# Cached keys turned in place, the first expert's inputs picked by a product, and the second layer's output product slot by slot

## The chip, the cores and the metric

One core of one Trainium2 chip runs the whole program. The metric is the device time in microseconds (us) from launch to end, the median of several runs. Every number is 32-bit float. TensorE (PE) multiplies, VectorE (DVE) and ScalarE (ACT) do elementwise work, GpSimd (POOL) and SyncE (SP) here only start transfers. Engines meet by semaphores: a counter that one instruction raises and another waits for.

## The reference, cut to what matters

A two-layer decoder step for 256 prompt tokens (one sequence) and 64 sample tokens (8 sequences of 8), width 1024, all with the same weights.

```
# layer 0: retention heads and block-sparse attention with a key cache
q, k, v, ... = split(rmsnorm(h) @ w_in_even)
k_past = cache_k[page_table[b]]              # sample sequence b: 16 pages of 128 keys, 8 heads of 64
gate   = q . mean(k_past, per 256 keys)      # the top 3 of 8 blocks are kept
o      = softmax(q . k / 8, kept and own keys) @ v
h      = h + concat(retention, o) @ w_out_even
h      = h + moe(rmsnorm(h))
# layer 1: Mamba-2 mixer
h = h + mamba(rmsnorm(h)) @ w_out_odd        # 2048 x 1024
h = h + moe(rmsnorm(h))
# moe: 4 groups of 4 experts, each token goes to 2 of the 16
moe(x) = sum over the two experts e of gate_e * (silu(x @ w_gate[e]) * (x @ w_up[e])) @ w_down[e]
```

## The kernel before

Weights and cached pages pass through `ring`, six slots of 128 x 4096 floats (2 MB each). `hT` holds the residual and `xnT` the normed input, both with channels on partitions and the 320 tokens along the row. PSUM is eight banks of 128 x 512; `four` is banks 0 to 3. Each engine's stream is written out by hand, and runs in that order.

**Attention (`attention_pe`, `attention_act`, `attention_dve`).** Eight turns, b = 0 to 7. Turn b does the retention and the prompt attention of head b, the scores of sample sequence b against its 2048 cached keys, and the values of sequence b-1. A key unit is two pages (128 x 1024 floats); a sequence has eight. SP loads units into four buffers in slot 3 (`k_unit`), a unit each time one is turned, and DVE turns each by 32 x 32 blocks into `kT`, slots 4 and 5 (`turn_keys`, L797). There is one `kT`, so turning for b+1 waits until the scores of b are done (`s_done`). The scores are 128 small products into `four` (L897) and wait, among others, for all eight units turned (`kt_turned`), for DVE's mask of the own scores (L1070) and for DVE's copy of the outputs of b-2 (`sm_out`, L1115). On DVE a turn runs: `ret.scale` (L608, waits for the head's decay table `dmat`), `ret.out` of the head before (L624 to L628), keys 0 and 1, `ret.update` half 0, a maximum, key 2, a maximum, `ret.update` half 1, `ret.spread` (L597), `offsets` (L1077 to L1095), keys 3 and 4, `prompt.mask`, keys 5 and 6, `prompt.probs` (L744), `normalise` (L1108), key 7, `own_mask`, `outputs`. On PE it runs: retention scores and states half 0, scores, prompt outputs of the head before (waits for `ret.out`), retention outputs (they end in `ret_o`), `turn_probs` part 0 (L922), states half 1 (L551), `values` part 0 (L937), `turn_probs` part 1, retention sums (L580), prompt scores (L697, L698), `values` part 1, prompt turn (L706), own scores, turn of the outputs. POOL loads the value pages and, behind the first two quarters of a turn, the next `dmat` (L675); the first of those waits for the first quarter used in `values`. Once in two turns SP also stores and reloads the retention state between two key units; it waits for the store to end before the reload.

**Output product, layer 0 (`even_out_pe`).** W_out is in slots 3, 4, 5; eight output chunks c through banks 0 to 3, each followed by the router's part of the chunk before (`route_part_pe`: squares' sum into bank 7, logits into bank 6).

**Routing and experts.** `route_dve` picks two experts for each token and computes the row (`slot_i`) of each in `x_slots`, a table in HBM with room for 64 (layer 0) or 96 (layer 1) tokens per expert. ACT writes the normed tokens, tokens on partitions, to `xn_tok` (L1264). POOL scatters those rows to `x_slots` by six indirect transfers (L1688, `rows_moved`); ACT loads expert e's rows back (`load_x`, L1556); PE turns them (`turn_x`, L1484); ACT and DVE copy them to `x_in`. DVE writes the largest count to `route_i` (step `FULL`, L1340), on which each engine branches; `few_pe`, `few_act`, `few_dve` are the branch for counts that fit. The expert loop on PE: `gate_up` of e for the first strip of 32 tokens (L1498), turn of the hidden values of e-1, `turn_x` of e+1, `down` of e-1 (L1518), and the other strips of `gate_up` of e. Layer 0 has two strips, layer 1 three. Expert e uses slots 0 to 2 or 3 to 5 by its parity: gate, up, down, 2 MB each. SP loads gate and up of e+2 when `gate_up` of e is done, down when `down` is.

**Output product, layer 1 (`odd_out_pe`, L2428).** W_out is in slots 0 to 3, its input `y_cat` in slots 4 and 5. Chunks 0 to 3 go through banks 0 to 3 over all four slots (order 0, 2, 3, 1), then chunks 4 to 7. The router's parts go between. Only when all eight chunks are done (`odd_out` at 8) does SP load the first two experts of layer 1 (L1754).

Of the kernel before, what the change touches and what calls it, by code (L numbers as in the profile page):

```python
# [19 lines left out]
P = 128  # L20
# [105 lines left out]
def build(nc, d):  # L126

    with ExitStack() as ctx:
# [135 lines left out]
        def route_rows_act(act, own, l):  # L264
# [7 lines left out]
            own.step_to(act.copy(route_rows[32:33, 0:NT], bank[7][32:33, 0:NT]), sem("norm_root"), k + 1)  # L272
# [6 lines left out]

        def route_part_pe(pe, l, c):  # L280
# [4 lines left out]
            mm = pe.matmul(bank[6][0:20, 0:NT], wr[:, l, c, :], xnT[:, c, 0:NT], start=(c == 0), stop=(c == KC - 1))  # L285
            if c == KC - 1:
                mm.then_inc(sem("routed"), 1)

        def norm_part_pe(pe, k, i):
# [3 lines left out]
            for j in range(c.start, c.stop):  # L293
                mm = pe.matmul(bank[7][:, cols], ones[:, :], sq[:, j, cols], start=(j == 0), stop=(j == KC - 1))
# [489 lines left out]
        kT_of = kT.rearrange("p (g c i) -> p g c i", g=N_PAGES, c=16)  # L784
        probs = part(0, 2, PAST_LEN, of=ring[:, 2, :])
        W_OUT_SLOTS = (3, 4, 5)
# [5 lines left out]
        def turn_keys(dve, b, u):  # L792

            i = UNITS * b + u
            dve.wait_ge(sem(f"k{u % 4}_loaded"), 32 * (i // 4 + 1))
            wait_pos(dve, "s_done", b)
            dve.transpose(kT[:, 1024 * u:1024 * u + 1024], k_unit[u % 4]).then_inc(sem("kt_turned"), 1)  # L797

        def first_keys_dve(dve):
            for u in range(UNITS):  # L800
                dve.wait_ge(sem("proj_done"), 13 if u < 4 else 18)
# [40 lines left out]
        def keys_sp(sp):  # L842
            for i in range(UNITS * DEC_BATCH):
                if i < 4:
                    sp.wait_ge(sem("proj_done"), 10)
                else:
                    sp.wait_ge(sem("kt_turned"), i - 3)
                if i == 8:
                    sp.wait_ge(sem("turned"), 4)
                    load_state(sp, 0)  # L850
                if i % 16 == 6 and i > 16:
                    store_state(sp, i // 16 - 1)
                page_loads(sp, "cache_k", k_unit[i % 4].rearrange("p (k n) -> p k n", k=2), 2 * i, f"k{i % 4}_loaded")
                if i % 16 == 6 and i > 16:
                    load_state(sp, i // 16)
# [1732 lines left out]
```

## Time and profile before

| | us |
|---|---|
| Median of 3 runs (1652.84 to 1665.17) | 1663.73 |
| Profiled execution, its own time | 1656.64 |
| Its span, first to last instruction | 1654.5 |
| PE busy, of the span | 1397.8 |
| DVE busy | 612.2 |

Stretches of the span: input projection to 198, attention 200 to 476, output product 476 to 539, routing 539 to 566, experts of layer 0 566 to about 840, Mamba mixer to 1216, output product 1216 to 1295, routing to 1332, experts 1332 to about 1620, end. An engine with much busy time isn't for that the one that sets the end: within a stretch the last wait to end does, so the views of waits and of order in time count for more than the sums.

### The profile page before, as it was taken

The page shows a single profiled execution, that of the slowest core. Times are in us where ns is not written, and L with a number is a line of the kernel's source. Part 1 is how long each engine was busy: PE and PEld are TensorE (multiplying, and loading weights), DVE is VectorE, ACT ScalarE, POOL GpSimd, SP SyncE. Part 2 cuts the span into 40 slices and gives each one's busy share as a digit, 9 for nine tenths or more (in the row PEclk, how much of TensorE's full clock was granted, in tenths as well). Part 3 has the DMA queues.
Part 4 walks back from the last instruction along what each step waited for, and adds up shares of the span by engine and source line. Part 5 has one row for each costly group of instructions (what it writes and reads, how often), then busy time and mean ns, then how long its engine had stood idle before and what let it go on. Part 6 is the DMA issues. An engine that isn't in the chain of part 4 may idle for free. (4 is left out here: it accounts for less than half of the span.)

```text
span 1654.5 us, 33201 instructions
## 1 busy us (share of the span) xinstructions
PE 1397.8 (84%) x13741; PEld 917.3 (55%) x13741; DVE 612.2 (37%) x1458; ACT 368.3 (22%) x956; POOL 111.2 (7%) x187
## 2 busy tenths in 40 slices
PE   5999878878889486777839999999889479999995
PEld 3434546546556354454526666666566246666674
DVE  3325157676511210011124787778810301111112
ACT  1011234545420200000012344433210111110011
POOL 0001102332210100000020000000000100000001
PEclk9999967787889699889969999999889779999997
DMA  9367348897870699999992355555330779999983
GB/s 312 142 238 261 122 130 271 277 331 265 310 248 2 240 383 388 396 394 388 354 270 66 106 159 170 174 165 157 123 98 0 283 251 397 394 382 385 392 313 116
DMA packets 198630, 407.73 MB, mean 246 GB/s; under 512 B 14632, under 2 KB 101401, under 8 KB 198425
## 3 DMA queue, kind: packets, MB, share of 16 engines
q1 hardware_dynamic: 163760, 333.21, 55.8%
q0 software_dynamic: 14880, 48.98, 8.9%
q10 hardware_dynamic: 19836, 23.36, 4.8%
q8 instruction: 112, 1.84, 0.5%
q14 instruction: 42, 0.34, 0.1%
HBM read 363.86 MB, written 41.64 MB: 245 GB/s over the span
## 5 line engine op out<-in xcount | busy, mean ns | idle before, releaser
L1498 PE MATMUL four<-ring,arena 128*32 128x256 f32 x4096 | 259.4, 409 | 70.3 <-issue 68.7
L1498 PEld LDWEIGHTS four<-ring,arena 128*32 128x32 f32 x4096 | 165.0, 118 | 156.3 <-issue 105.1
L2029 PE MATMUL four<-xnT,ring 128*128 128x320 f32 x768 | 215.9, 435 | 0.0
L2029 PEld LDWEIGHTS four<-xnT,ring 128*128 128x128 f32 x768 | 142.5, 190 | 62.0 <-issue 8.0
L1518 PE MATMUL bank<-ring,arena 128*32 128x256 f32 x2560 | 144.8, 380 | 5.1 <-issue 2.7
L1621 DVE TENSOR_TENSOR arena<-arena,four 128x128 f32<-128x128 f32 x64 | 18.5, 289 | 321.6 <-ACT arena L1564 321.6
L1518 PEld LDWEIGHTS bank<-ring,arena 128*32 128x32 f32 x2560 | 96.5, 110 | 43.4 <-issue 9.6
L1564 ACT ACTIVATE arena<-four 128x128 f32<-128x128 f32 x64 | 17.8, 278 | 335.6 <-PE four L1498 335.6
L797 DVE STREAM_TRANSPOSE ring<-ring 128x1024 f32<-128x1024 f32 x64 | 76.3, 1225 | 37.4 <-PE four L897 15.4
L839 POOL DMA_DIRECT2D ring<-in_cache_v x128 | 69.0, 539 | 221.5 <-issue 195.1
L374 PE MATMUL four<-ring,xnT 128*128 128x512 f32 x160 | 72.9, 612 | 0.0
L2428 PE MATMUL four<-ring 128*128 128x320 f32 x256 | 69.9, 434 | 0.0
L1484 PE MATMUL four<-ident,arena 64*128 64x64 f32 (+1 forms) x256 | 25.7, 244 | 44.4 <-DMA arena<-x_slots 44.4
L1631 DVE COPY arena<-bank 128x256 f32<-128x256 f32 x40 | 17.0, 425 | 119.0 <-PE bank L1518 119.0
L2428 PEld LDWEIGHTS four<-ring 128*128 128x128 f32 x256 | 48.3, 190 | 21.2 <-issue 1.6
L1498 PE MATMUL bank<-ring,arena 128*32 128x256 f32 x1024 | 58.6, 379 | 0.0
L1166 PE MATMUL four<-catT,ring 128*128 128x320 f32 x192 | 53.6, 436 | 0.5 <-DVE catT L1115 0.5
L374 PEld LDWEIGHTS four<-ring,xnT 128*128 128x128 f32 x160 | 30.8, 196 | 39.5 <-issue 39.2
L1484 PEld LDWEIGHTS four<-ident,arena 64*128 64x128 f32 (+1 forms) x256 | 21.9, 145 | 48.4 <-issue 48.4
L1498 PEld LDWEIGHTS bank<-ring,arena 128*32 128x32 f32 x1024 | 39.9, 110 | 15.4
L2322 DVE SCALAR_TENSOR_TENSOR arena<-arena,cos 128x256 f32<-128x256 f32 x96 | 46.5, 485 | 3.4
L1166 PEld LDWEIGHTS four<-catT,ring 128*128 128x128 f32 x192 | 35.9, 190 | 18.0 <-DVE hT L1177 2.1
(413 smaller groups left out, 1873.0 us busy)
## 6 DMA issues: line engine op xcount, KB each, us to landing
ring<-in_w_expert_down SPq DMA_DIRECT2D x32, 2048.0 KB, 13.0
ring<-in_w_expert_gate SPq DMA_DIRECT2D x32, 2048.0 KB, 13.8
ring<-in_w_expert_up SPq DMA_DIRECT2D x32, 2048.0 KB, 19.1
ring<-in_cache_k SPq DMA_DIRECT2D x128, 256.0 KB, 4.5
ring<-in_cache_v POOLq DMA_DIRECT2D x128, 256.0 KB, 5.9
ring<-in_w_in_even SPq DMA_DIRECT2D x9, 2048.0 KB, 15.7
ring<-in_w_in_odd SPq DMA_DIRECT2D x16, 1024.0 KB, 10.0
ring<-in_w_in_odd SPq DMA_DIRECT2D x16, 512.0 KB, 10.8
```

Of the source, the lines that this page charges most:

```text
L374: mm = pe.matmul(b[:, :], xnT[:, k, P * t:P * t + P], slot_k[n % N_SLOTS][:, k, :], start=(k == 0), stop=(k == KC - 1))
L797: dve.transpose(kT[:, 1024 * u:1024 * u + 1024], k_unit[u % 4]).then_inc(sem("kt_turned"), 1)
L839: eng.dma_start(dst[:, k, :], d[cache][0][bass.ds(page, 1)].rearrange("a s h e -> s (a h e)"))\
L1166: mm = pe.matmul(bank[c % 4][:, 0:NT], slot_f[W_OUT_SLOTS[k // 4]][:, k % 4, P * c:P * c + P], catT[:, k, :], start=(k == 0), stop=(k == 11))
L1484: mm = pe.transpose(bank[half][:, cap * c:cap * c + cap], x_rows[0:cap, par, P * (4 * half + c):P * (4 * half + c) + P], ident[0:cap, 0:cap])
L1498: mm = pe.matmul(bank[2 + s][pair_rows(p), 0:256].rearrange("p (q n) -> p q n", q=2), x_in[par][:, k, 32 * s:32 * s + 32], w[:, :, k, P * ...
L1518: mm = pe.matmul(bank[6 + n % 2][pair_rows(c), 0:256], hid_t[:, s, 32 * f:32 * f + 32], slot_f[3 * par + 2][:, f, 256 * c:256 * c + 256], ...
L1564: act.activation(sil_s[:, s, :], bank[2 + s][:, 0:P], ACT.Silu).then_inc(sem("sil_done"), 1)
L1621: dve.tensor_tensor(hid_s[e % 2][:, s, :], sil_s[:, s, :], bank[2 + s][:, P:2 * P], ALU.mult).then_inc(sem("hid_done"), 1)
L2029: mm = pe.matmul(bank[c % 3][:, 0:NT], w[:, k, P * (c % 4):P * (c % 4) + P], xnT[:, k, 0:NT], start=(k == 0), stop=(k == KC - 1))
L2322: own(dve.scalar_tensor_tensor(out=acc_p, in0=r[:, k:k + SEQ], scalar=w, in1=acc_p, op0=ALU.mult, op1=ALU.add))
L2428: mm = pe.matmul(bank[c % 4][:, 0:NT], slot_f[s][:, k, P * c:P * c + P], y_cat[:, 4 * s + k, :], start=(s == 0 and k == 0), stop=(s == 1 a ...
```

## The change

Three things, in one diff.

*Attention.* Slots 3, 4 and 5 become three half-sequence blocks used in rotation: half h of sequence b lies in block (2b + h) mod 3. A unit is loaded to its place and DVE turns it onto itself. So the first half of b+1 can be loaded and turned while the scores of b run; its second half goes where the first half of b was, and loads when the scores of b are done. SP loads half a sequence at a time. The score products read two blocks in the order of their slots, and ACT puts halves back in order when it takes them. On PE, retention sums go ahead of states half 1, prompt scores ahead of `turn_probs` part 1, the turn of the outputs ahead of the own scores. On DVE, keys 0 to 3 go ahead of `ret.update`, `prompt.mask` ahead of `offsets`, key 4 behind it, and keys 5, 6, 7 behind `normalise`.

*First expert.* Its rows aren't fetched from `x_slots`: DVE compares each token's place in expert 0 with the numbers 0 to 127 (one more small product makes them), which gives `picked`, tokens by places, of zeros and ones; `pick_x` multiplies `xn_tok` by it. The scatter stays, for the other experts.

*Output product of layer 1.* Slot by slot over all eight chunks and all eight banks; the router's sums and logits of this layer move to banks 0 and 1. SP loads expert pieces into slots as they come free: gate 0, down 0, gate 1 after the first, second and third slot, the last three at the end.

```diff
-        k_unit = [ring[:, 3, 1024 * i:1024 * i + 1024] for i in range(4)]
-        kT = ring[:, 4:6, :].rearrange("p s n -> p (s n)")
+        def half_block(b, half):
+            return (2 * b + half) % K_BLOCKS                  # K_BLOCKS = 3
+        def key_unit(b, u):
+            at = 1024 * (u % 4)
+            return k_blocks[:, half_block(b, u // 4), at:at + 1024]
...
-            wait_pos(dve, "s_done", b)
-            dve.transpose(kT[:, 1024 * u:1024 * u + 1024], k_unit[u % 4]).then_inc(sem("kt_turned"), 1)
+            dve.wait_ge(sem(name), n * (b + 1))
+            dve.transpose(key_unit(b, u), key_unit(b, u)).then_inc(sem("kt_turned"), 1)
...
+            for b in range(DEC_BATCH):                         # keys_sp
+                sp.wait_ge(sem("s_done"), b + 1)
+                if b + 1 < DEC_BATCH:
+                    load(b + 1, 4, 5, 6, 7)
+                if b + 2 < DEC_BATCH:
+                    sp.wait_ge(sem("kt_turned"), UNITS * (b + 1) + 4)
+                    load(b + 2, 0, 1, 2, 3)
+                if b % 2 == 1 and b + 1 < DEC_BATCH:
+                    store_state(sp, b // 2)
+                    load_state(sp, b // 2 + 1)
...
                 ret.outputs(b)                                 # attention_pe
                 if last:
                     turn_probs(b - 1, 0)
+                ret.sums(b)
                 ret.states(b, 1)
                 if last:
                     values(b - 1, 0)
-                    turn_probs(b - 1, 1)
-                ret.sums(b)
                 prompt.scores(b)
                 if last:
+                    turn_probs(b - 1, 1)
                     values(b - 1, 1)
...
-                keys(b + 1, 0, 1)                              # attention_dve
+                keys(b + 1, 0, 1, 2, 3)
                 ret.update(b, 0)
                 maxima(b, 0)
-                keys(b + 1, 2)
                 maxima(b, 1)
                 ret.update(b, 1)
                 if b + 1 < HEADS:
                     ret.spread(b + 1)
+                prompt.mask(b)
                 offsets(b)
-                keys(b + 1, 3, 4)
-                prompt.mask(b)
-                keys(b + 1, 5, 6)
+                keys(b + 1, 4)
                 prompt.probs(b)
                 if last:
                     normalise(b - 1)
-                keys(b + 1, 7)
+                keys(b + 1, 5, 6, 7)
...
+            pe.matmul(bank[2][:, 0:P], ones[:, :], earlier[:, :], start=True, stop=True)     # route_pe
+            step(dve.tensor_scalar(rem, place[:, :, 0:1], -1.0, None, ALU.add))              # route_dve
+            for t in range(3):
+                own(dve.tensor_scalar(picked[:, t, 0:CAP[l]], bank[2][:, 0:CAP[l]], rem[:, t, :], None, ALU.is_equal))
...
+            def pick_x():
+                for half in range(2):
+                    for c in range(4):
+                        at = P * (4 * half + c)
+                        for t, n in TILES:
+                            mm = pe.matmul(bank[half][:, cap * c:cap * c + cap], xn_tok[0:n, t, at:at + P], picked[0:n, t, 0:cap],
+                                           start=(t == 0), stop=(t == 2))
+                    mm.then_inc(sem("xs_turned"), 1)
-            turn_x(0, 0)
+            pick_x()
...
-            for c0 in (0, 4):                                  # odd_out_pe
-                for s in (0, 2, 3, 1):
+            for i, s in enumerate((0, 2, 3, 1)):
+                slot_loaded(pe, s, 18 if s == 3 else 19)
+                for c in range(KC):
+                    for k in range(4):
+                        mm = pe.matmul(bank[c][:, 0:NT], slot_f[s][:, k, P * c:P * c + P], y_cat[:, 4 * s + k, :],
+                                       start=(i == 0 and k == 0), stop=(i == 3 and k == 3))
...
-            sp.wait_ge(sem("odd_out"), KC)
-            for e in range(2):
-                for q in range(3):
-                    expert_piece(sp, 1, e, e, q)
+            for n, e, q in ((1, 0, 0), (2, 0, 2), (3, 1, 0), (3 + KC, 0, 1)):
+                sp.wait_ge(sem("odd_out"), n)
+                expert_piece(sp, 1, e, e, q)
+            for q in (1, 2):
+                expert_piece(sp, 1, 1, 1, q)
```

## Rows read from the trace of the kernel before

**Rows 1.** Page, part 2: DMA busy tenths in 40 slices of 41.4 us.

```profile
DMA  9367348897870699999992355555330779999983
```

**Rows 2.** Busy time in stretches: us, PE, PEld, DVE, ACT, POOL (instructions), clock, DMA, GB/s.

```profile
276.40:307.60 31.20, 28.24 (x357) 19.13 (x353) 22.02 (x42) 15.29 (x52) 9.17 (x17) 0.73 0.83 282
...
700.00:800.00 100.00, 78.91 (x1200) 51.08 (x1199) 10.27 (x29) 7.53 (x23) 0.00 (x0) 0.89 1.02 392
...
1400.00:1500.00 100.00, 91.94 (x1601) 65.63 (x1594) 14.46 (x37) 10.21 (x30) 0.00 (x0) 1.00 1.03 392
```

**Rows 3.** Waits of PE, 200 to 476 us: total, times, longest.

```profile
PE bank L706 <- DVE arena L744: 24.1, 8, 7.9
...
PE four L897 <- DVE catT L1115: 6.1, 3, 2.1
```

**Rows 4.** Waits of DVE in the same stretch.

```profile
DVE arena L608 <- issue: 15.6, 6, 4.1
...
DVE ring L797 <- DMA ring<-in_cache_k: 11.8, 6, 3.6
```

**Rows 5.** Page, part 5: the turning of a key unit on DVE.

```profile
L797 DVE STREAM_TRANSPOSE ring<-ring 128x1024 f32<-128x1024 f32 x64 | 76.3, 1225 | 37.4 <-PE four L897 15.4
```

**Rows 6.** Timeline of PE, DVE and POOL, turn 2, then turn 6's table.

```profile
282.24 1.87 PE L551 MATMUL bank<-arena,xnT 64*64 64x128 f32 x8
...
284.04 1.94 PE L937 MATMUL bank<-ring,xnT 128*32 128x128 f32 x32
...
300.63 6.97 PE L897 MATMUL four<-ring,sin 32*16 32x512 f32 x128
...
286.10 0.67 DVE L597 TENSOR_TENSOR xnT<-arena,bmask 64x512 f32<-64x512 f32 x1
...
303.33 0.56 DVE L608 TENSOR_TENSOR arena<-bank,arena 128x384 f32<-128x384 f32 x1 [4.13 <-issue]
...
306.73 0.49 DVE L628 TENSOR_TENSOR catT<-catT,arena 128x320 f32<-128x320 f32 x1
...
295.83 0.54 POOL L675 DMA_DIRECT2D arena<-in_c_dmat  x1
...
423.75 0.54 POOL L675 DMA_DIRECT2D arena<-in_c_dmat  x1
...
427.58 0.56 DVE L608 TENSOR_TENSOR arena<-bank,arena 128x384 f32<-128x384 f32 x1 [1.93 <-issue]
```

**Rows 7.** Timeline of routing and the first expert, layer 0.

```profile
545.01 1.41 PE L1244 MATMUL four<-arena,ones 128*128 128x48 f32 x6
...
548.22 0.14 DVE L1340 CAST route_i<-most 1x1 int32<-1x1 f32 x1
...
561.82 1.12 ACTq L1556 DMA_DIRECT2D arena<-x_slots  x2
...
565.61 1.08 PE L1484 MATMUL four<-ident,arena 64*128 64x64 f32 x8 [17.45 <-DMA arena<-x_slots]
...
567.37 6.18 PE L1498 MATMUL four<-ring,arena 128*32 128x256 f32 x64 [0.68 <-DVE arena L1617]
...
574.11 7.11 PE L1498 MATMUL four<-ring,arena 128*32 128x256 f32 x128
...
578.03 0.38 SPq L1754 DMA_DIRECT2D ring<-in_w_expert_gate  x1
```

**Rows 8.** The same, layer 1.

```profile
1293.18 0.38 SPq L1754 DMA_DIRECT2D ring<-in_w_expert_gate  x1
...
1305.34 0.14 DVE L1340 CAST route_i<-most 1x1 int32<-1x1 f32 x1
...
1325.37 0.81 ACTq L1556 DMA_DIRECT2D arena<-x_slots  x2
...
1332.24 1.51 PE L1484 MATMUL four<-ident,arena 96*128 96x96 f32 x8 [26.96 <-DMA arena<-x_slots]
...
1349.29 0.38 SPq L1754 DMA_DIRECT2D ring<-in_w_expert_gate  x1
```

More of the change, by code:

```diff
@@ L271, in route_rows_act @@
             act.wait_ge(sem("norm_sum"), k)
-            own.step_to(act.copy(route_rows[32:33, 0:NT], bank[7][32:33, 0:NT]), sem("norm_root"), k + 1)
+            own.step_to(act.copy(route_rows[32:33, 0:NT], bank[SUMS_BANK[k]][32:33, 0:NT]), sem("norm_root"), k + 1)
         def route_setup_dve(dve, own):
@@ L842, in keys_sp, with load @@
         def keys_sp(sp):
[L843 to L855, printed above, removed]
+            def load(b, *units):
+                for u in units:
+                    name, n = unit_loaded(u)
+                    page_loads(sp, "cache_k", key_unit(b, u).rearrange("p (k n) -> p k n", k=2), 2 * (UNITS * b + u), name)
+            sp.wait_ge(sem("proj_done"), 10)
+            load(0, 0, 1, 2, 3)
+            sp.wait_ge(sem("proj_done"), 13)
+            load(0, 4, 5, 6, 7)
+            sp.wait_ge(sem("turned"), 4)
+            load_state(sp, 0)
+            sp.wait_ge(sem("proj_done"), 18)
+            sp.wait_ge(sem("kt_turned"), 4)
+            load(1, 0, 1, 2, 3)
+            for b in range(DEC_BATCH):
[8 more added lines that the diff above has]
+                    load_state(sp, b // 2 + 1)
             w_out_sp(sp)
@@ L891, in scores @@
                 wait_pos(pe, "sm_out", b - 1)
+                lo, hi = sorted((half_block(b, 0), half_block(b, 1)))
+                pages = k_pages[:, lo:hi + 1:hi - lo]
                 for g in range(2):
@@ L897, in scores @@
                                 mm = pe.matmul(bank[a][32 * j:32 * j + 16, :], q_win[b % 2][r, 2 * j + half, 8 * g:8 * g + 16],
-                                               kT_of[r, :, 4 * j + 2 * g + half, :], start=(g == 0 and half == 0),
+                                               pages[r, :, :, 4 * j + 2 * g + half, :], start=(g == 0 and half == 0),
                                                stop=(g == 1 and half == 1))
@@ L987, in windows, with scores @@
                     act.copy(q_win[b % 2][:, :, 16 * g:16 * g + 8], q_rep[:, g, :, 8 * b:8 * b + 8]).then_inc(sem("q_win_set"), 1)
-            def scores(b):
-                par = b % 2
+            def scores(b, part):
+                par, turned = b % 2, half_block(b, 0) > half_block(b, 1)
                 act.wait_ge(sem("s_done"), b + 1)
                 wait_pos(act, "p_turned", 5 * (b - 1))
-                for n in range(N_BLOCKS):
+                for n in range(4 * part, 4 * part + 4):
+                    at = 64 * ((n + 4) % 8 if turned else n)
                     ins = act.activation(probs[:, par, BLOCK * n:BLOCK * n + BLOCK].rearrange("p (g a i) -> p a g i", g=2, a=4),
-                                         four[:, :, 64 * n:64 * n + 64].rearrange("p a (g i) -> p a g i", g=2), ACT.Identity,
+                                         four[:, :, at:at + 64].rearrange("p a (g i) -> p a g i", g=2), ACT.Identity,
                                          accum_out=blk_sum[:, par, n:n + 1])
@@ L1035, in attention_act @@
                     pm_take_outputs(act, own, b - 1)
-                scores(b)
+                scores(b, 0)
+                scores(b, 1)
                 ret_squares(act, own, b)
@@ L1190, in build @@
         route_rows = part(8000, NTP)[0:33, :]
+        picked = part(9400, 3, 96)
         ROUTE_STEPS = 9
```

58 lines of the change are left out of this document (28 added, 30 removed).

## The prediction, made before the run

> **What bounds the kernel now.** I read the page first, for which stretches are full of what, then the stretches' busy times, then each engine's waits, and last the order in time around the three edits.
>
> In both expert stretches DMA is the bound: its share is 1.02 and 1.03 at 392 GB/s [rows 2]. PE is busy 79 and 92 of 100 us there; making it faster would win nothing, and only an earlier start of the weight loads moves the end. Ahead of these stretches DMA idles: the slice at 1241 to 1282 us reads 0 [rows 1].
>
> In the attention no engine is full. The reader should see in one turn (31.2 us) that PE is busy 28.2 us but at a granted clock of 0.73, a mix of its levels 1.2 and 2.4 GHz, so that its busy time is partly slow time [rows 2]. PE's waits there are for DVE: 24.1 us for the prompt's probabilities and, in three turns, 6.1 us for the copy of the outputs [rows 3]. DVE in turn waits 11.8 us for key pages and 15.6 us in front of L608 [rows 4]; that line waits for the decay table.
>
> **Part 1, the attention.** Turn 2 by its order in time (scores done at 276.4, those of turn 3 start at 300.63 and end at 307.6) [rows 2, 6].
>
> *Off DVE's path.* Eight turnings at 1.225 us [rows 5]. Before, six of them stand between the retention outputs (281.3) and the next scores, now four: 2.4 us less. Keys 0 to 3 run under the scores instead. Their cover is DVE's idle time from the end of `ret.out` to `ret_o`: it ends at 307.2 [rows 6], `ret_o` comes about 5 us after scores done, at 312.6, and four turnings are 4.9 us. That fits with 0.5 us to spare; if the cover is gone, each us of it is a us of the turn.
>
> *The key waits.* In turns 1, 3 and 5 SP stands at the state's store and reload with key unit 7 behind it; DVE waits about 3 us for it and PE 2.0 us for the copy behind that. With all loads ahead of the state this goes: 6.1 us in three turns [rows 3, 4].
>
> *On DVE's path.* `prompt.mask` now stands ahead of `offsets`, so DVE waits for the prompt's scores with `offsets`, key 4, the probabilities, `normalise`, three keys and the copy that releases the next scores all behind it. PE: states start after the sums, 282.24 + 0.7, 1.87 us; first half of the values 2 x 1.8 us; prompt scores about 1.2 us: done at 289.6 [rows 6]. DVE is through `ret.spread` at about 286.3 (it stood at 286.10 with key 2 in front; now the states' later end holds it). So it waits 3.2 us at the slow clock. In turn 4, where PE ran fast to the same point, the like sum is 1.5 us.
>
> *Net.* Slow-clock turn without a key wait: -2.4 - 1.0 (the small key wait of turn 2) + 3.2 = -0.2. Turns 1, 3, 5: another 2.0. Fast-clock turn: -2.4 + 1.5 and the small key wait, some -2. Turn 0 has no values to wait behind: about -1.5. The last turn has no keys to save and pays for `mask` ahead of `offsets`: +1.5, as its chain runs through prompt probabilities, L706 and the last exponentials. I take a third of the middle turns fast: six turns give 6.1 and about 3 more, in all -9. Bounds: 0 (all turns slow, half the key waits replaced by PE's own chain, which at the slow clock is done only 0.5 us after DVE's) and -20 (all fast, 3 us a turn).
>
> *What is next late.* The decay table. POOL issues it at 295.83, 11.8 us after the first values start (284.04), behind value pages; L608 starts at 303.33, 7.5 us later, and `ret.out` ends at 307.2 [rows 6]. That is 0.4 us before turn 3's scores end, and PE's next step waits for it. The new PE order starts the values 0.8 us later. So without a faster table no turn would get shorter. In turn 6, where no more keys are loading, the table's issue at 423.75 is followed by L608 at 427.58: 3.8 us [rows 6]. In the new order all keys are loaded in the 11 us after scores done (4 MB at 392 GB/s [rows 2]), before the table is issued; I expect 4 to 5 us, 3 us earlier than now. This carries the turn.
>
> The input projection's first keys load and turn while PE multiplies: no change. W_out's first slot is asked for some 10 us later, at the last scores, still 40 us ahead of its use: nothing. The extraction by halves on ACT is the same eight instructions.
>
> **Part 2, the first expert.** Layer 0 [rows 7]. PE stood 17.45 us until 565.61 for rows from `x_slots`, then a turn, and the first strip of gate and up took 6.18 us. Now: `FULL` written at 548.4, plus 0.9 us for four more small DVE steps; about 1.5 us for the branch. `pick_x` is 24 products, 48 instructions as the trace counts them. The nearest row is L1244, same weights and 48 columns: 1.41/6 = 0.235 us each at the slow clock, so 11.3 us; at the fast clock half. I take 9.5: 550.8 to 560.3. Copies 0.9 us, first strip 3.6 us at the fast clock (half of 7.11) or 6.2: done at 564.8 or 567.4. Then PE needs expert 1's rows. The scatter is as before, so they land at 565.6 at the best. Turn 0.7 us, second strip 3.6 us: 569.9 (slow: 571.7, and with an 11.3 us pick 573.5), where SP asks for expert 2's gate at 578.03 now. Gain 8; bounds 4.5 and 8.5. All later weight loads follow each other at DMA's rate, so it reaches the end of the stretch whole. The cost is hidden under the wait for rows; were the rows in time, the pick would cost its 9.5 us less the turn's 1.
>
> The clock at the strip after the pick is the open point. After the 17.45 us gap the strip took 6.18 us where full speed is 3.6 [rows 7]: the 1.2 GHz level. The Trainium skill (TensorE: Matmul & The Clock Gate, "The HAM clock gate") says that the half clock is the default and activity releases it: by that rule the pick warms the array and the strip takes 3.6 us; by the bare row it would take 6.2 and the gain be 1.8 us less.
>
> **Part 3, layer 1.** The new loop has the same products, and PE was never short of a slot; W_out's last slot landed long before its first use and is used later now. Cost 0, bounds -1 and +2 (the last parts of the router stand behind the last chunk). Three expert pieces load in DMA's empty slice [rows 1] and three at the end: 6.3 MB at 392 GB/s, 16 us, so they are through at about 1309, where all six from 1293.18 took until 1325 [rows 8]. That matters for the rows: in layer 0 they were ready for ACT's load at 561.82, 13.5 us after `FULL`; in layer 1 at 1325.37, 19.9 us after it, as the scatter shared DMA with weights; the load itself then took 6.9 us against 3.8 [rows 7, 8]. With layer 0's figures, and half a us for 96 rows: ready at 1319, landed at 1323.2. Pick and first strip end by then (1306.4 + 1.5 + 9.5 + 1 + 3.6 = 1322.0). Turn 0.9, two strips 7.0: 1331.1, against 1349.29 now. Gain 18; bounds 14 (pick and strip slow) and 20. DMA is the bound after it here too [rows 2].
>
> **The sum.** -9 - 8 - 18 = -35. The profiled execution took 1656.6, 7.1 below the median of the runs: 1621.6 by it, 1628.7 by the median. I forecast 1627.
>
> **Rivals.**
> 1. *PE runs fast through the turns* (less idle, clock up): -20 in the attention, -46: 1616. For it: turn 4. Against: the slow phases begin even where PE has no gap in front.
> 2. *The attention gives nothing*: the wait of `prompt.mask`, or the table, takes what the keys gave; -26: 1637. For it: my own sum for turn 2.
> 3. *The pick is slow and the rows stay late* (19 in both layers), with little in the attention: 1644. With even that missing, the change does nothing that can be measured; for that DMA would have to end its stretch by bytes alone, against its idle slices.
> 4. *Slower: the keys' burst meets the decay table.* Sixteen pages are now asked for at once; if turning of the first half slips, its reload, the state and the table meet. The Trainium skill (Trainium Kernel Development and Optimization, "Key Constraints") says that queues of SP, ACT and POOL share the same 16 DMA engines and interleave. The price by rows: table issued 22.4 us after scores done at the slow clock (10.6 to the values, 11.8 behind them), landing in 12.9 us (the longest of a cached page) and 3.9 us to the end of `ret.out`: a turn of 39 instead of 31.6, over six turns +45, with -26: 1683. It decides from a turn of 36 us on. Against: DMA's share in a turn is 0.83 [rows 2].
>
> **Chances.** Forecast 0.45 (its own range 1619 to 1636), rival 1 0.18, rival 2 0.22, rival 3 0.11 (0.03 of it no change at all), rival 4 0.04. The range leaves out rival 4 and the ends of 1 and 3: 1610 to 1645. A measurement tells 1%, 17 us, from no change: faster by more 0.89, within 0.07, slower 0.04.
>
> **What would show it.** No key wait on DVE and no wait of L897 for L1115; L608 starting within 5 us of the table's issue; DVE waiting 1.5 to 3 us before L730 each turn; turns of 29 to 31 us. PE idle ahead of the second expert's rows, not the first's; SP's load of expert 2 at 22 us after `FULL` in layer 0, 26 in layer 1. The forecast is wrong if the table or the prompt's scores are the new last wait of every turn, or if the pick takes over 12 us.

## The result, and the profile after

The changed kernel takes 1638.92 us (median of 4 runs, 1637.90 to 1644.40), the kernel before 1661.49 beside it (4 runs, 1652.84 to 1665.17): ratio 0.986, 95% interval 0.9825 to 0.9896. That is 22.6 us faster; the forecast was 35 (1627, range 1610 to 1645). The profiled execution took 1638.56 us, span 1636.7, which is 18.1 less than the one before. So the time lies in the range, 12 us above the forecast. All three parts gave less than priced, and the range held with little to spare: its upper end, 1645, is about what the lower bounds of the three parts add up to (0, 4.5 and 14 us off 1663.73).

The page of the changed kernel, part 2 (40 slices of 40.9 us) and part 5. The slice at 1241 to 1282 us, which read 0 in [rows 1], has no counterpart any more: the slices from 1227 us on read 3, 5 and 5, with the early weights of layer 1, the first of them asked for at 1229.76. (The other 0, at the output product of layer 0, stays.) Keys are turned as often and as fast as in [rows 5], but DVE's idle time ahead of them is down to 2.8 us, 2.7 of it for pages, where the pages alone cost 11.8 [rows 4].

```profile
DMA  9357359989870699999992355555343559999983
...
L810 DVE STREAM_TRANSPOSE ring<-ring 128x1024 f32<-128x1024 f32 x64 | 74.7, 1215 | 2.8 <-DMA ring<-in_cache_k 2.7
```

Waits of PE in the attention of the changed kernel (207 to 474 us), then those of DVE: total, times, longest. Against [rows 3, 4]: the wait for the copy of the outputs fell from 6.1 to 1.5 us, the one for the prompt's probabilities from 24.1 to 17.3. Grown or new are those for value pages (9.3, one of 6.7 in the last turn; 1.0 before), for `ret.out` of the head before, which hangs on the decay table (L716: 8.5; 4.1 before), for the state's reload (1.8), and DVE's for the prompt's scores (18.5; 3.4 before). DVE's wait in front of the scale has hardly changed: 14.9, where it was 15.6.

```profile
PE bank L708 <- DVE arena L746: 17.3, 8, 5.7
PE bank L961 <- DMA ring<-in_cache_v: 9.3, 2, 6.7
PE bank L716 <- DVE catT L630: 8.5, 3, 3.9
PE bank L567 <- DMA arena<-in_state_ret: 1.8, 2, 1.1
PE four L921 <- DVE catT L1141: 1.5, 1, 1.5
```

```profile
DVE arena L732 <- PE bank L700: 18.5, 8, 3.5
DVE arena L610 <- issue: 14.9, 6, 5.8
```

From one turn of the changed kernel (scores done 302.4 to 329.5) into the next (to 366.5), in order of time (start, duration). SP needs 16.93 us to issue sixteen key pages. The state's store stands behind them, and its reload waits for the store to land, 11.6 us after its issue. The table comes 7.7 us after its issue by POOL: DVE has waited 5.75 us for it, PE 3.56 for DVE, then 1.06 for the state. The first of the two turns took 27.0 us, the second, which pays for this, 37.0.

```profile
303.19 16.93 SPq L851 DMA_DIRECT2D ring<-in_cache_k  x16
320.17 0.45 SPq L685 DMA_DIRECT2D out_ret_sample<-arena  x1
...
321.32 0.54 POOL L677 DMA_DIRECT2D arena<-in_c_dmat  x1
329.02 0.56 DVE L610 TENSOR_TENSOR arena<-bank,arena 128x384 f32<-128x384 f32 x1 [5.75 <-issue]
331.81 0.39 SPq L681 DMA_DIRECT2D arena<-in_state_ret  x1
...
333.06 0.68 PE L716 MATMUL bank<-arena 128*64 128x256 f32 x2 [3.56 <-DVE catT L630]
...
336.79 1.19 PE L567 MATMUL bank<-arena 128*128 128x256 f32 x2 [1.06 <-DMA arena<-in_state_ret]
```

Layer 0 in order of time, to be read against [rows 7]. The pick takes 13.34 us, the first strip 5.68. The second expert's rows are asked for at 563.55, before the pick is over, and PE doesn't wait for them. Expert 2's gate is asked for at 575.02, where it was 578.03.

```profile
550.84 13.34 PE L1522 MATMUL four<-arena 128*128 128x64 f32 x48 [2.88 <-DVE arena L1373]
563.55 1.13 ACTq L1594 DMA_DIRECT2D arena<-x_slots  x2
564.86 5.68 PE L1536 MATMUL four<-ring,arena 128*32 128x256 f32 x64 [0.68 <-DVE arena L1655]
570.47 0.71 PE L1513 MATMUL four<-ident,arena 64*128 64x64 f32 x8
575.02 0.38 SPq L1792 DMA_DIRECT2D ring<-in_w_expert_gate  x1
```

Layer 1, against [rows 8]: ACT asks for the rows 12.3 us after the start of `FULL` (1301.95) instead of 20.0, and again PE waits for none.

```profile
1302.96 14.19 PE L1522 MATMUL four<-arena 128*128 128x96 f32 x48 [2.25 <-DVE arena L1373]
1314.24 3.27 ACTq L1594 DMA_DIRECT2D arena<-x_slots  x2
1318.07 6.24 PE L1536 MATMUL four<-ring,arena 128*32 128x256 f32 x64 [0.92 <-DVE arena L1655]
1332.41 0.38 SPq L1792 DMA_DIRECT2D ring<-in_w_expert_gate  x1
```

The same kernel's two picks as stretches (us, busy of PE, PEld, DVE, ACT, POOL, then clock, DMA, GB/s): PE is busy from end to end at a granted clock of 0.50, the 1.2 GHz level.

```profile
550.84:564.18 13.34, 13.34 (x48) 11.39 (x48) 2.85 (x16) 0.37 (x1) 4.68 (x5) 0.50 0.81 311
1302.96:1317.15 14.19, 14.19 (x48) 11.38 (x48) 3.16 (x17) 0.57 (x2) 4.97 (x6) 0.50 0.79 289
```

### The profile page after: what moved, and what is told of

Same layout as the page of the kernel before. It is cut to its first block and busy times, and to the rows that moved or that the text cites. A ratio compares the mean times of both kernels' runs of the same rounds, so it can differ in the third digit from the quotient of the medians.

```text
span 1636.7 us, 33313 instructions
## 1 busy us (share of the span) xinstructions
PE 1419.8 (87%) x13825; PEld 936.8 (57%) x13825; DVE 613.1 (37%) x1466; ACT 368.2 (22%) x956; POOL 111.3 (7%) x187
## 5 line engine op out<-in xcount | busy, mean ns | idle before, releaser
L1659 DVE TENSOR_TENSOR arena<-arena,four 128x128 f32<-128x128 f32 x64 | 18.5, 289 | 321.2 <-ACT arena L1602 321.2
L376 PEld LDWEIGHTS four<-ring,xnT 128*128 128x128 f32 x160 | 30.9, 196 | 39.5 <-issue 39.2
L1536 PEld LDWEIGHTS bank<-ring,arena 128*32 128x32 f32 x1024 | 39.9, 110 | 15.4
L1190 PEld LDWEIGHTS four<-catT,ring 128*128 128x128 f32 x192 | 37.6, 199 | 19.3 <-issue 3.0
L1726 POOL DMA_INDIRECT x_slots<-arena,slot_i x12 | 11.4, 951 | 513.1 <-DVE route_i L1369 424.4
L1731 POOL DMA_INDIRECT arena<-y_slots,slot_i x6 | 5.7, 948 | 566.9 <-DMA y_slots<-arena 565.7
L1609 ACT COPY arena<-bank 128x256 f32<-128x256 f32 x40 | 14.9, 372 | 105.6 <-PE bank L1556 105.6
L270 ACT ACTIVATE arena<-hT 128x320 f32<-128x320 f32 x16 | 7.5, 471 | 133.2 <-DVE hT L2490 71.2
## 6 DMA issues: line engine op xcount, KB each, us to landing
ring<-in_w_expert_down SPq DMA_DIRECT2D x32, 2048.0 KB, 12.9
ring<-in_w_in_odd SPq DMA_DIRECT2D x16, 1024.0 KB, 11.8
```

The lines of the kernel that those rows point to most:

```text
L376: mm = pe.matmul(b[:, :], xnT[:, k, P * t:P * t + P], slot_k[n % N_SLOTS][:, k, :], start=(k == 0), stop=(k == KC - 1))
L1190: mm = pe.matmul(bank[c % 4][:, 0:NT], slot_f[W_OUT_SLOTS[k // 4]][:, k % 4, P * c:P * c + P], catT[:, k, :], start=(k == 0), stop=(k == 11))
L1536: mm = pe.matmul(bank[2 + s][pair_rows(p), 0:256].rearrange("p (q n) -> p q n", q=2), x_in[par][:, k, 32 * s:32 * s + 32], w[:, :, k, P * ...
L1609: act.copy(y_rows[:, e % 2, s, :], bank[6][:, 0:256]).then_inc(sem("y_taken_a"), 1)
L1659: dve.tensor_tensor(hid_s[e % 2][:, s, :], sil_s[:, s, :], bank[2 + s][:, P:2 * P], ALU.mult).then_inc(sem("hid_done"), 1)
```

## The experiments

Every kernel was timed beside the kernel before (1660.2 to 1661.4 us in the three sets). Attention varies by some 8 us between profiles of the same code (below), and each kernel has one profile, so each part is also measured there by itself, between fixed points: *attention* from the end of the first scores to the output product; *product* from there to the router's first transpose; *layer 0* and *layer 1* from that transpose to the first transpose of the picked results; "x2", in brackets, is the distance from that transpose to SP's load of expert 2.

| Kernel | Ratio, 95% interval | Attention | Product | Layer 0 (x2) | Layer 1 (x2) |
|---|---|---|---|---|---|
| before | 1 | 262.4 | 63.6 | 316.5 (38.7) | 339.4 (52.8) |
| changed | 0.986 (0.9825 to 0.9896) | 261.1 | 66.5 | 313.1 (34.2) | 325.6 (39.4) |
| e1, attention only | 1.0005 (0.9976 to 1.0034) | 263.0 | 65.8 | 317.7 (37.8) | 339.6 (53.1) |
| e2, pick only | 0.9945 (0.9924 to 0.9966) | 270.0 | 65.5 | 311.3 (33.7) | 332.7 (46.7) |
| e3, product of layer 1 only | 0.994 (0.9918 to 0.9962) | 265.8 | 65.7 | 314.4 (37.6) | 327.5 (40.2) |
| e4, warm router | 0.9848 (0.9815 to 0.9882) | 265.0 | 66.1 | 311.1 (31.3) | 319.5 (32.4) |
| e5, late down load | 0.9862 (0.9835 to 0.989) | 261.3 | 66.6 | 312.0 (34.3) | 326.2 (39.4) |
| e6, early table | 0.9893 (0.9854 to 0.9932) | 261.6 | 66.5 | 312.7 (34.2) | 325.8 (39.4) |
| e7, early store | 0.9888 (0.9849 to 0.9927) | 267.8 | 65.0 | 316.1 (35.6) | 326.4 (39.5) |
| e8, warm attention | 0.9827 (0.9796 to 0.9857) | 262.2 | 66.0 | 311.3 (34.0) | 325.8 (39.4) |
| e9, table and store | 0.9854 (0.9815 to 0.9893) | 261.6 | 66.2 | 311.5 (34.1) | 326.0 (39.4) |
| e10, e9 + e5 + e4 | 0.9809 (0.9779 to 0.9839) | 252.2 | 63.6 | 313.2 (32.3) | 318.5 (32.8) |
| e11, e10 + e8 | 0.9779 (0.975 to 0.9809) | 259.0 | 63.6 | 312.7 (32.5) | 318.9 (32.8) |
| e12, before + early table | 0.9967 (0.9943 to 0.9992) | 266.1 | 66.0 | 317.8 (37.9) | 339.6 (53.0) |

**e1 to e3: one part each on the kernel before.** No new code; e1 has only the key blocks and the new orders, e2 only `picked` and

```diff
-            turn_x(0, 0)
+            pick_x()
```

and e3 only the slot-by-slot product with

```diff
-            sp.wait_ge(sem("odd_out"), KC)
+            for n, e, q in ((1, 0, 0), (2, 0, 2), (3, 1, 0), (3 + KC, 0, 1)):
+                sp.wait_ge(sem("odd_out"), n)
```

> The kernel before with the attention part of the change alone (keys turned in place, new orders on PE, DVE, SP, W_out slots). Theory A, from the two traces: the attention wins back only 1 to 2 us from first to last scores and the cold start of the output product costs about 3, so the time is within 3 us of before (ratio 0.998 to 1.002). Theory B, the forecast: 9 us faster (0.995). In the profile, A expects the longest turn to be one with the state's reload or the decay table late, about 36 us, others 27 to 33, and the first stretch of the output product at a low clock behind a wait of some 7 us for the value pages.

> The kernel before with the picked inputs of the first expert alone, in both layers. Theory A (the parts overlap in layer 1): layer 0 gives 4 to 5 us; in layer 1 the second expert's rows are asked for at the old time, behind the six weight pieces (about 20 us after FULL), and PE waits for them, so that layer 1 gives about 9 instead of 13; in all 13 to 14 us faster, ratio 0.992. Theory B (the pick carries little): layer 1 gives under 4, in all under 8 us. The pick itself at 13 to 14.5 us in both layers, clock 0.50.

> The kernel before with the second layer's output product slot by slot and the early loads of experts 0 and 1 of layer 1, nothing else. Theory A (rows are late because they share DMA with the weights): the rows become ready 12 us after FULL instead of 20 and land in 4, and layer 1 alone gives 12 us, almost the whole of what both parts give together there (13.4); ratio 0.993. Theory B (the pick is what wins in layer 1): under 6 us. The product itself costs within 0.5 us of before in both.

The attention alone measures nothing: 1660.7 against 1660.2 us, with an interval from 4 us faster to 6 slower (theory A). The pick alone gives 9 us, between its theories (13 to 14, and under 8), as layer 1 gave 6.7 and not 9. The product alone gives 10 to 11 (theory A). The table shows that pick and product overlap: in layer 1 the product alone takes 12 us off, the pick alone 7, both together 14. Its x2 column says it finer: 52.8 falls by 12.6 with the product, by 6.1 with the pick, by 13.4 with both. Beside the early weights the pick is worth 0.8 us there by x2, 1.9 by the stretch. In layer 0 it is worth about 4.

The rows of layer 1 show why. Without the early weights (pick only) ACT asks for the rows 20 us after `FULL`, and PE waits for the second expert's:

```profile
1326.78 0.81 ACTq L1570 DMA_DIRECT2D arena<-x_slots  x2
1333.96 1.54 PE L1489 MATMUL four<-ident,arena 96*128 96x96 f32 x8 [5.33 <-DMA arena<-x_slots]
...
1344.01 0.38 SPq L1768 DMA_DIRECT2D ring<-in_w_expert_gate  x1
```

With the early weights and no pick, ACT asks for the rows 11.9 us after `FULL`, and PE, which waits 15.4 us for them, goes on 3.4 us later (product only):

```profile
1319.70 0.81 ACTq L1558 DMA_DIRECT2D arena<-x_slots  x2
1323.14 1.51 PE L1486 MATMUL four<-ident,arena 96*128 96x96 f32 x8 [15.40 <-DMA arena<-x_slots]
...
1339.14 0.38 SPq L1756 DMA_DIRECT2D ring<-in_w_expert_gate  x1
```

So a cold pick of 14.2 us fills just the time that the rows, no longer held up, would have taken.

**e4: keep PE busy through the router.** On the changed kernel; `warm(1)` also behind the second piece, `warm(2)` behind the fourth.

```diff
+            def warm(n):
+                for k in range(n):
+                    pe.matmul(bank[5][:, 0:NT], ident[:, :], xnT[:, k, 0:NT], start=True, stop=True)
...
             for i in range(4, 6):
                 piece(i)
+            warm(4)
```

> The changed kernel with seven idle products of 128x128 by 128x320 on PE between the router's steps (one behind the second piece, two behind the fourth, four behind the sixth), into a bank that nobody reads then: the output stays the same. Theory A (the pick is slow because the clock fell in PE's gaps ahead of it, and does not rise in it): the pick starts at the full clock and takes 7 us instead of 13.3 and 14.2, then PE waits for the second expert's rows: expert 2's load comes 3 us earlier in layer 0 and 5 to 6 us in layer 1, in all 8 to 9 us faster than the changed kernel. Theory B (the pick's own form, a weight load of 128 rows for each 64 or 96 columns, brings the clock down whatever came ahead): the clock falls inside the pick, it stays over 12 us and the gain is under 1 us. Theory C: the pick is bound by its weight loads at any clock and stays at 13 us at a clock of 1.00.

Stretches of the warm kernel: the layer-0 pick up to its first half and from there, then the layer-1 pick and the first strip behind it.

```profile
554.00:557.90 3.90, 3.90 (x25) 3.36 (x26) 1.59 (x10) 0.00 (x1) 2.84 (x3) 1.00 1.03 396
557.90:564.20 6.30, 6.29 (x24) 5.28 (x24) 1.23 (x6) 0.37 (x1) 1.84 (x2) 0.52 1.02 402
...
1305.43:1313.51 8.08, 8.08 (x48) 6.51 (x48) 3.02 (x16) 0.57 (x2) 4.68 (x5) 1.00 1.01 400
1314.44:1318.10 3.66, 3.66 (x64) 2.34 (x64) 0.00 (x0) 1.07 (x1) 0.00 (x0) 1.00 0.38 107
```

Theory A holds for layer 1: pick 8.08 instead of 14.19, strip 3.66 instead of 6.24, expert 2 asked for 7.0 us sooner, and the stretch is 6.1 shorter at its end. In layer 0 there is something of theory B: the pick starts at the full clock and loses it half-way, with PE busy throughout; it takes 10.19 us, the gain at expert 2 is 2.9 and at the stretch's end 2.0, no more than kernels with the changed kernel's code there differ by themselves (311.3 to 316.1). Theory C is wrong. In the runs the kernel is 2 to 3 us faster than the changed one, which the intervals can't separate, and not A's 8 to 9; by the table the gain in layer 1 was partly eaten by an attention 4 us longer than in the profile of the changed kernel, with the same code.

**e5: the down weights behind the last values.**

```diff
             sp.wait_ge(sem("p_turned"), 40)
-            expert_piece(sp, 0, 0, 0, 2)
             sp.wait_ge(sem("v_used"), 32)
             expert_piece(sp, 0, 0, 0, 0)
             expert_piece(sp, 0, 0, 0, 1)
+            expert_piece(sp, 0, 0, 0, 2)
```

> The changed kernel; the load of the first expert's down weights (2 MB) moves from ahead of the last values to behind them (SP waits for the last value pages to be used and then loads gate, up, down). Theory A (this load shares the DMA engines with the last value pages and holds them up): the last pages land about 4 us after their issue instead of 7.6, PE's wait for them falls from 6.7 to some 3 us, and the output product starts some 3 us earlier and less cold: 3 to 6 us faster than the changed kernel. Theory B (POOL's issue of one page after the other, 1.15 us each, is what ends late): under 1 us; the wait stays above 6 us.

The last value page in the changed kernel, then in e5: issued at 462.76 and waited for until 470.39, 7.6 us; here 464.63 and 468.15, 3.5 us. That the down load holds pages up is shown, and not by these two alone: in the profiles of all kernels the last value pages landed in 6.8 to 8.6 us where they were issued behind that load, and in 3.0 to 5.0 where they were issued over a microsecond ahead of it. But PE's two waits for values fell only from 9.3 to 4.7 us, the product still starts at the 1.2 GHz level (clock 0.55 over its first 6.9 us; 0.56 before) and lasts as long, and the ratio didn't move.

```profile
462.76 0.54 POOL L851 DMA_DIRECT2D ring<-in_cache_v  x1 [0.61 <-issue]
...
470.39 1.94 PE L961 MATMUL bank<-ring,arena 128*32 128x128 f32 x32 [6.71 <-DMA ring<-in_cache_v]
```

```profile
464.63 0.54 POOL L851 DMA_DIRECT2D ring<-in_cache_v  x1 [0.61 <-issue]
...
468.15 1.93 PE L961 MATMUL bank<-ring,arena 128*32 128x128 f32 x32 [1.65 <-DMA ring<-in_cache_v]
```

**e6, e7, e9: the table, the state's store, both.**

```diff
             for b in range(DEC_BATCH):                  # e6, e9
+                if b + 1 < HEADS:
+                    load_dmat(pool, b + 1)
                 if b:
                     values_load(pool, 4 * b)
                     values_load(pool, 4 * b + 1)
-                if b + 1 < HEADS:
-                    load_dmat(pool, b + 1)
...
+                if b % 2 == 1 and b + 1 < DEC_BATCH:    # e7, e9
+                    store_state(sp, b // 2)
                 if b + 2 < DEC_BATCH:
                     sp.wait_ge(sem("kt_turned"), UNITS * (b + 1) + 4)
                     load(b + 2, 0, 1, 2, 3)
                 if b % 2 == 1 and b + 1 < DEC_BATCH:
-                    store_state(sp, b // 2)
                     load_state(sp, b // 2 + 1)
```

> The changed kernel; POOL issues the decay table of the next head ahead of the turn's first value pages, as soon as the previous table has been used, instead of between the second and third group of value pages. Theory A (the table is the last wait of the slow turns, as the forecast feared): the 14.9 us that DVE waited in front of the scale in six turns and PE's 8.5 us in front of the prompt's outputs fall to under 3 us each, and the attention is 6 to 10 us shorter than in the changed kernel. Theory B (behind it PE's own low clock and the prompt's probabilities decide): the waits go, the attention changes by less than 3 us, as PE waits for other things instead.

> The changed kernel; in the turns that change the state, SP stores the state ahead of the eight loads of the keys after next and reloads it behind them. Theory A (store and reload stand late because of 16 page loads at about 1 us each in front of them): the reload is issued some 10 us earlier, PE's wait for the state (1.1 and 0.8 us in two turns) goes, and the turns with a reload are 1 to 3 us shorter. Theory B: SP stands at the store for the state's update with the keys behind it, these come 6 us later, and DVE waits for keys: 0 to 4 us slower.

> The changed kernel with both the earlier decay table and the earlier state store, which by themselves shortened nothing: with the table early, PE stood 6.0 us for the state's reload in one turn; with the store early, DVE stood up to 6.3 us for the table. Theory A (the two cover each other; each is late in the turns where the state changes): together PE waits for neither, no turn is over 34 us, and first to last scores take 198 to 206 us instead of 217: 10 to 18 us faster than the changed kernel. Theory B (POOL's and SP's page loads in pairs of turns set the pace, 65 us for two turns whatever the order): each fast turn is still followed by one of 36 us or more, and the attention changes by less than 4 us.

With the table early, DVE no longer waits for it, and PE stands for the state instead (e6):

```profile
268.19 0.39 SPq L681 DMA_DIRECT2D arena<-in_state_ret  x1
...
274.63 1.19 PE L567 MATMUL bank<-arena 128*128 128x256 f32 x2 [5.99 <-DMA arena<-in_state_ret]
```

With the store early, the state is never waited for, and the table is (e7; 19.4 us in six turns, PE's wait behind it 14.5):

```profile
265.73 0.56 DVE L610 TENSOR_TENSOR arena<-bank,arena 128x384 f32<-128x384 f32 x1 [5.96 <-issue]
```

In e6 the attention keeps its length, as its theory B had it. For e7 neither theory holds: the wait for the state went, but the turns aren't shorter, and DVE doesn't wait for keys. At 1642.9 and 1642.6 us both are some 4 us above the changed kernel, with intervals that overlap its own.

So each stands behind the other, as theory A of e9 had it. But with both moved (e9) A's number failed and B's came: first to last scores took 217.4 us, as in the changed kernel (217.2), a turn of 27.1 us is still followed by one of 37.2, and the ratio stayed. The reload was issued at 321.32, and PE could go on with it only 15.7 us later:

```profile
321.32 0.60 SPq L681 DMA_DIRECT2D arena<-in_state_ret  x1
...
336.99 1.19 PE L567 MATMUL bank<-arena 128*128 128x256 f32 x2 [5.73 <-DMA arena<-in_state_ret]
```

Its three reloads took 11.7 us at the median from issue to landing, where the changed kernel's, issued later, took 4.8 (the changed kernel, then e9). The stretch around shows DMA full:

```profile
arena<-in_state_ret SPq DMA_DIRECT2D x3, 512.0 KB, 4.8
```

```profile
arena<-in_state_ret SPq DMA_DIRECT2D x3, 512.0 KB, 11.7
```

```profile
325.00:330.00 5.00, 5.00 (x116) 2.23 (x99) 1.89 (x3) 0.00 (x0) 2.15 (x4) 0.84 1.06 374
330.00:335.00 5.00, 0.81 (x6) 0.41 (x4) 4.62 (x4) 3.40 (x17) 1.06 (x2) 0.84 1.05 369
```

The queue order was not the cause alone: behind a fast turn (27 us) DMA is full from 320 to 340 us, and the reload, needed first, was in flight together with pages that are needed later. The eight value pages that POOL issued behind it, at 322.04 to 330.08, all landed before it. That the full DMA is what made the reload slow is argued, not shown: no run moved the pages out of its way. The Trainium skill (Trainium Kernel Development and Optimization, "Key Constraints") says that the queues of SP, ACT and POOL run on the same 16 DMA engines and interleave. The trace agrees: SP's reload and POOL's pages were in flight at once, at a DMA share of 1.06.

**e8 and e11: keep PE busy in the attention.**

```diff
                 if last:
+                    idle(7, 12)
                     prompt.outputs(b - 1)
...
+                pe.wait_ge(sem("ret_root"), h + 1)
+                idle(4, 12)
                 pe.wait_ge(sem("pm_probs"), h + 1)
-                pe.wait_ge(sem("ret_root"), h + 1)
```

> The changed kernel with 12 idle products of 128x128 by 128x128 on PE ahead of the prompt's outputs and 12 ahead of the turning of the prompt's probabilities, in each turn, where PE waited 8.5 and 17.3 us in all; the output stays the same. Theory A (PE's clock falls in these gaps and the slow half of each turn is the price: the forecast's first rival): the granted clock stays at 1.00 in most of the attention, turns take 27 us like the one fast turn, and the attention is 12 to 20 us shorter. Theory B (the turns are set by DVE, the table and the state): the clock rises but the attention is shorter by less than 5 us. Theory C: 24 products in a turn are not enough; the clock falls as before, and they cost up to 1.5 us a turn where they run at the low clock.

> The changed kernel with the earlier table, the earlier store, the later load of the first down weights, and the seven idle products in the router. If the parts add: attention as in the run with table and store, the wait for the last value pages 3 to 4 us shorter, 3 us in layer 0 and 7 us in layer 1: 12 to 15 us faster than the run with table and store alone. If DMA bounds the expert stretches by bytes, only half of the router's 10 us arrives at the end.

> The run before plus the idle products in the attention (12 ahead of the prompt's outputs, 12 ahead of the turning of the prompt's probabilities). Theory A (the low clock in the slow half of each turn is now on the path): the clock stays at 1.00, turns of 27 us, another 5 to 12 us faster. Theory B (with no late table or state PE has few gaps, the clock stays up by itself, and the idle products only delay): within 2 us or slower by up to 6.

The attention as one stretch in the changed kernel, then in e8 and e11: the clock is 0.86 and 0.87, where it was 0.75.

```profile
207.00:474.00 267.00, 215.86 (x2788) 146.80 (x2787) 165.79 (x323) 124.67 (x416) 64.64 (x120) 0.75 0.81 268
```

```profile
207.00:474.00 267.00, 235.74 (x3117) 177.53 (x3086) 163.51 (x327) 124.64 (x416) 64.14 (x119) 0.86 0.81 268
```

```profile
207.00:474.00 267.00, 238.94 (x3129) 179.33 (x3112) 164.11 (x328) 124.59 (x416) 64.12 (x119) 0.87 0.80 264
```

In the profile the attention didn't get shorter (262.2; 261.1 in the changed kernel), so theory A's 12 to 20 us are wrong. But that execution, 1637.04 us, was the slowest of six, and the median is 1630.87: 5 us below the changed kernel by the ratios, and 6 below e5, timed in the same set with the same attention (1635.27 to 1639.06). So a gain of some 5 us is likely, though the intervals overlap, and whether PE's low clock is a cause or only a result of its waits isn't settled. e10 and e11 add up what was learnt. Their profiles show the router's 7 us of layer 1 whole, the product starting at the full clock (63.6 us, 2.9 less), and in e10 an attention without a wait for the state, 252.2 us; that execution, 1621.22 us, was the fastest of its six. e10 (1626.72) is 12 us faster than e9 by the medians, 7 by the ratios, against 12 to 15 expected. e11 is the fastest kernel run, 1623.66 us against 1660.88, and its interval lies below that of the changed kernel. It is 3 us ahead of e10 by the medians, 5 by the ratios, which the intervals don't separate: the same sign as in e8, and again short of a proof.

**e12: the early table alone on the kernel before**, the same edit as in e6.

> The kernel before with nothing but the decay table issued ahead of the turn's first value pages. Theory A (in the old order the key pages, the keys' turning and the copy behind them end each turn, the table only near them): less than 3 us faster. Theory B (the table was the last wait in the old order too): DVE's 15.6 us in front of the scale go and the attention is 6 us or more shorter.

1655.3 against 1660.9 us, ratio 0.9967: 5.5 us faster, with an interval from 1 to 9, so between the theories, with neither excluded. DVE's 15.6 us in front of the scale went, and its waits for key pages grew to 14.4 us. In the old order, too, the next late thing was close behind. Still, by the medians this one move gives more on the kernel before than the whole new attention does (e1), and nothing on the changed kernel (e6).

## Why the prediction was right, and where it was off

The direction and the range came true, the sum did not: of 35 us, 22.6 came. The attention gave nothing that can be measured, and the two other parts ended at or just below their own lower bounds. That the total is still in the range owes more to the range's width than to the parts, and is in so far luck. By the signs that the forecast set itself, one of wrongness was met: the pick took over 12 us in both layers.

*The attention, -9.* The waits named did go: key pages, and PE's for the copy of the outputs. The price of `prompt.mask` was right too (1.5 to 3.2 us a turn forecast; 18.5 us in eight turns, 2.3 each). The step that failed is "all keys are loaded in the 11 us after scores done ... before the table is issued; I expect 4 to 5 us". It took DMA's rate for SP's: sixteen pages take SP 16.9 us to issue, so the table (5.2 us at the median, 1.3 less than before and not 3; 7.7 in the slow turn) and the state, which the sum had not priced at all, meet them. I had written that this step carries the turn. The table stayed late, waits for state and value pages were added, and e1 measures 0 (within 6 us). That these waits are the whole cause isn't shown: e9 took away the table's (3.9 us of PE's 8.5 behind it stay) and measured no gain, and PE's clock, untouched by it, may hold some 5 us (e8). The mean of the three profiles with the old order is 266.1 us, of the three with the new one 263.0.

*The product behind it, 0.* By the means of three and three profiles it costs 1.2 us more, which is less than the spread in the old order (63.6 to 65.7). It takes 63.6 us where it starts at the full clock (before, e10, e11) and 65.0 to 66.6 where it starts at 0.50, and two of the three profiles with the old order do so too. Missed was the down load: it follows `p_turned`, which in the changed kernel comes while the last value pages are still being issued (459.86, the last page at 462.76).

*Layer 0, -8.* Measured about 4 (4.5 at expert 2 and 3.4 at the stretch's end in the two profiles), at or just below the lower bound of 4.5. The step that failed is the pick at 9.5 us, "over 12 us" being the point named as wrong: it took 13.34, 0.278 us for each of the 48 instructions where L1244 gave 0.235 at the same clock. At the row's price it would have been 11.3: 1.8 us of the miss is the clock, which the 9.5 had as partly fast, and 2.0 the price, taken from products of 48 columns where these have 64. And the strip took 5.68 us, as the bare row said, not 3.6. So the second expert's rows, the bound in the forecast, were there before PE was.

The choice between row and rule was made the wrong way. The Trainium skill (TensorE: Matmul & The Clock Gate, "The HAM clock gate") says that activity releases the half clock. The measurement differs and decides: 13.3 us of a PE without a gap stayed at 0.50. e4 shows that the pick's clock depends on what lies ahead: with PE kept busy through the router, pick and strip ran fast in layer 1.

*Layer 1, -18.* Measured 13.4 to 13.8, just below the bound of 14. The part on the early weights was right: rows asked for 12.2 us after the end of `FULL` (13.5 forecast), nothing lost in the product (80.7 us from the turned tails to the router, before and after), and e3 shows that it carries 12 of the 14. What failed is again the clock of pick and strip, 4.7 and 2.6 us over their terms. With these warm the layer gives 20 (e4), more than forecast.

*The rivals.* The time nearest to the measured one is rival 2's, 1637, and its half on the attention is what happened, together with the slow pick of rival 3; rival 3's late rows did not. Rival 1's 20 us in the attention didn't come even with the clock raised (e8), though some 5 may have. Rival 4's mechanism is there: the table came 7.7 us after its issue and the turn took 37.0 us. But over the eight turns it cost no more than the attention's gain. The parts by the profiles are -2 for the attention with the product behind it, -4 and -14: about -20, beside -22.6 by the medians.

## What to carry to other kernels

Price a burst of loads by the issuing queue's time per load as well as by bytes, and list everything queued behind it, down to the smallest transfer; when one late arrival is removed, look for what is due in the next few us. Moving that too can gain nothing where DMA is full (e9). If a product is put in place of a wait, price it at the clock that PE has after waiting, and see whether idle products ahead of it are cheaper than the cold run. Where two parts shorten the same wait, run each alone: their gains don't add.

## What the runs showed of the hardware that was not expected

PE can lose its full clock inside a stretch without a gap: in e4 the 64-column pick ran 3.90 us at 1.00 and the rest at 0.52, PE being busy 10.19 of 10.19 us, whereas the 96-column pick kept 1.00 for 8.08 us. The router's steps and the idle products ahead of both were the same, with gaps of at most 0.76 us. From below, 13.34 and 14.19 us of picks without a gap didn't raise it; it rose in the strips behind them (mean 0.64 over 5.68 us, 0.58 over 6.24). Why, no run shows.

A page load with its address from a register takes SP 1.06 us to issue (16 in 16.93 us), about as long as on POOL (1.15), where 256 KB at 392 GB/s would need 0.67.

A 512 KB reload issued ten us earlier, into a full DMA, landed no earlier: 4.8 us at the median in the changed kernel, 11.7 to 12.9 in e9 to e11. A 256 KB value page issued behind a 2 MB load took 6.8 to 8.6 us to land, one issued over a microsecond ahead of it 3.0 to 5.0.

The same instructions in the attention took from 262.4 to 270.0 us in profiles of three kernels that don't differ there, with turns between 28 and 40 us; with the new order fast turns of 27 us and slow ones of up to 41 follow each other. A change worth under 5 us in it can't be judged from one profile.
